# Two of layer 1's memory key products change places: from the head of layer 0's expert stage to the joint before latent attention

**Profile.** One profiled execution on the slowest core, in us unless ns is written; L12 is line 12 of the kernel. 1 busy time (PEld: TensorE's weight loads), 2 busy tenths in 40 slices (PEclk: granted clock), 3 DMA queues, 4 the chain that ended last, 5 costly groups with the idle time before them and its releaser, 6 DMA issues.

```text
span 1014.5 us, 12987 instructions
## 1 busy us (share of the span) xinstructions
PE 850.9 (84%) x5174; PEld 528.2 (52%) x5174; DVE 331.3 (33%) x801; ACT 183.9 (18%) x445; POOL 36.9 (4%) x69
## 2 busy tenths in 40 slices
PE   4999979999999876768876898989997678776775
PEld 4888554685468442343424466458646434342342
DVE  2899973212231221122122246120323122221123
ACT  3300022211211100011012336320221110100002
POOL 3100000000000000000000006300000000000000
PEclk9999989999979988899888998999996998988898
DMA  8796441406428999999998450044040999999993
GB/s 276 214 348 216 135 135 48 164 0 249 163 86 357 400 420 422 422 422 422 421 406 321 140 192 1 21 166 135 32 165 2 414 421 421 423 421 423 421 422 155
DMA packets 75376, 264.27 MB, mean 260 GB/s; under 512 B 9104, under 2 KB 34706, under 8 KB 50750
## 3 DMA queue, kind: packets, MB, share of 16 engines
q1 hardware_dynamic: 75134, 262.91, 66.7%
q10 hardware_dynamic: 192, 0.68, 0.2%
HBM read 262.53 MB, written 1.05 MB: 260 GB/s over the span
## 4 chain that ended last, share of the span: by engine, by line
PE 51%; DMA 30%; DVE 14%; issue 1%; ACT 1%; SPq 1%; POOL 1%; POOLq 0%; DVEq 0%; ACTq 0%
DMA ring<-in_moe_w_down_dram 15%; PE bank L1574 14%; DMA ring<-in_moe_w_up_dram 14%; DVE scratch L1171 9%; PE bank L1562 7%; PE bank L1754 6%; PE bank L1789 5%; PE bank L1734 2%; PE bank L1798 2%; PE bank L1896 2%; PE bank L1674 1%; PE bank L1869 1%; PE bank L1651 1%; PE bank L1813 1%; PE bank L1917 1%
## 5 line engine op out<-in xcount | busy, mean ns | idle before, releaser
L1754 PE MATMUL bank<-ring,scratch 128*32 128x256 f32 x2048 | 151.7, 421 | 50.4 <-DMA ring<-in_moe_w_up_dram 40.8
L1754 PEld LDWEIGHTS bank<-ring,scratch 128*32 128x32 f32 x2048 | 74.9, 121 | 125.4 <-DMA ring<-in_moe_w_up_dram 55.8
L1789 PE MATMUL bank<-ring,scratch 128*32 128x512 f32 x512 | 73.4, 725 | 47.7 <-DMA ring<-in_moe_w_down_dram 39.1
L1574 PE MATMUL bank<-ring,hT 128*128 128x512 f32 x256 | 110.6, 592 | 0.0
L1171 DVE SCALAR_TENSOR_TENSOR scratch<-scratch,prmT 128x256 f32<-128x256 f32 x232 | 93.1, 477 | 0.0
L807 ACT ACTIVATE scratch<-bank 128x512 f32<-128x512 f32 (+3 forms) x86 | 44.7, 521 | 237.8 <-PE bank L1789 110.6
L1574 PEld LDWEIGHTS bank<-ring,hT 128*128 128x128 f32 x256 | 48.6, 190 | 59.6 <-issue 58.8
L1364 DVE TENSOR_TENSOR scratch<-scratch,bank 128x256 f32<-128x256 f32 x16 | 6.7, 421 | 206.0 <-ACT scratch L961 135.7
L1734 PE MATMUL bank<-scratch,xhat 128*128 128x128 f32 x512 | 65.8, 291 | 4.6 <-DVE scratch L1340 4.6
L1734 PEld LDWEIGHTS bank<-scratch,xhat 128*128 128x128 f32 x512 | 63.9, 205 | 10.9 <-issue 10.9
L1789 PEld LDWEIGHTS bank<-ring,scratch 128*32 128x32 f32 x512 | 19.4, 129 | 89.9 <-issue 79.5
(11 more groups left out here) (210 smaller groups left out, 855.3 us busy)
## 6 DMA issues: line engine op xcount, KB each, us to landing
ring<-in_moe_w_gate_dram SPq DMA_DIRECT2D x64, 1024.0 KB, 17.3
ring<-in_moe_w_up_dram SPq DMA_DIRECT2D x64, 1024.0 KB, 19.0
ring<-in_moe_w_down_dram SPq DMA_DIRECT2D x64, 1024.0 KB, 17.9
ring<-in_xa_wkv_dram SPq DMA_DIRECT2D x16, 1024.0 KB, 12.3
ring<-in_conv_w_in_dram SPq DMA_DIRECT2D x8, 1024.0 KB, 11.9
ring<-in_xa_wq_dram SPq DMA_DIRECT2D x8, 1024.0 KB, 8.6
ring<-in_xa_wo_dram SPq DMA_DIRECT2D x8, 1024.0 KB, 5.2
ring<-in_conv_w_out_dram SPq DMA_DIRECT2D x4, 1024.0 KB, 6.3
```

The source lines that it names most:

```text
L1574: ins = mm(b[:, :], lhsT=src[:, k, t * P:(t + 1) * P], rhs=unit(u0 + k // 4, 4, HALF)[:, k % 4, :], start=(k == 0), stop=(k == KD - 1))
L1754: ins = mm(b[e * SLOTS:(e + 1) * SLOTS, half * FF:(half + 1) * FF], lhsT=xg[:, k, q * QUAD + e, :], rhs=w[e][:, k, :], start=(half == k == ...
L1789: ins = mm(bs[f][e * SLOTS:(e + 1) * SLOTS, :], lhsT=hmidT[:, c, e * SLOTS:(e + 1) * SLOTS], rhs=w[e][:, c, f * HALF:(f + 1) * HALF], star ...
```

**Timings so far.**

| what | value |
|---|---|
| median of 3 runs | 1009.77 us (1008.97 to 1011.32) |
| the profiled execution's own time | 1016.32 us |
| its span in the profile | 1014.5 us |
| mean granted TensorE clock | 0.922 of full speed |
| TensorE busy | 850.9 us (84%) |
| VectorE, ScalarE busy | 331.3 us (33%), 183.9 us (18%) |
| moved by DMA | 264.27 MB, mean 260 GB/s |
| chain that ended last | PE 51%, DMA 30%, DVE 14% |

**Reference program.**

```python
for i in range(2):
    hn = rms_norm(h, norm_mix[i])
    h = h + (conformer_conv(hn, ...) if i == 0 else mla(hn, ...))
    m = rms_norm(mem, norm_mem[i])
    h = h + mem_cross_attention(rms_norm(h, norm_xa[i]), m, xa_wq[i], xa_wkv[i], xa_wo[i])
    h = h + hierarchical_moe(rms_norm(h, norm_ffn[i]), ...)
# in mem_cross_attention: the keys hang on the memory alone, not on h
k, v = jnp.split(m @ wkv, 2, axis=-1)     # k: 256 x 1024, in four column blocks of 256
# in hierarchical_moe
for e in range(32):
    y = y + combine[:, e:e + 1] * ((silu(x @ w_gate[e]) * (x @ w_up[e])) @ w_down[e])
```

**Change tried.** Products 0 and 1 of layer 1's keys, with their two transfers and the copies of their results, leave the expert prologue and become ordinary tiles behind layer 0's expert stage, ahead of the transposes (`n4`) with which latent attention begins. Their units now lie in the ring behind the last expert unit and ahead of the down projection's. On ScalarE the two copies come after the two statistics of the norm and before its share of the `n4` copies.

```diff
-    U_LATE = U_MOE0 + len(FIRST_UNITS)
+    U_LATE = U_MOE0 + 3 * E
@@ tiles
         if l == 1:
+            for j in range(LATE_KEYS):
+                tiles.add(f"xk1_{j}", "act")
             for j in range(4):
                 tiles.add(f"n4_{j}", alt[j % 2])
@@ SyncE, sweep
-                late = [("key", j) for j in range(s.late)]
-                for i, what in enumerate(FIRST_UNITS + late + TURN_UNITS[:RING]):
-                    if what[0] == "key":
-                        by_channel(U_XK[1][what[1]], A["xa_wkv"][1], 256 * what[1])
-                        continue
+                for i, what in enumerate(FIRST_UNITS + TURN_UNITS[:RING]):
@@ SyncE
             moe(0)
+            for j in range(LATE_KEYS):
+                by_channel(U_XK[1][j], A["xa_wkv"][1], 256 * j)
             p_by_k(U_DOWN, A["mla_w_down"][0], 0, HALF)
@@ ScalarE, run_part
-                if pl.part == "prologue" and pl.repeat is None and pl.s.late:
-                    for j in range(LATE_KEYS):
-                        act.wait_ge(late_filled, j + 1)
-                        copy(xkT[1][:, 2 * j:2 * j + 2, :], banks[LATE_BANK + j][:, :].rearrange("p (a b) -> p a b", a=2)).then_inc(late_kept, 1)
@@ ScalarE
                 rms(4, h[:, t, :], t, xhat[:, t, :])
+            for j in range(LATE_KEYS):
+                keys(1, j)
             gained("n4", R_MIX + 1)
@@ TensorE, run_part, end of the prologue
-                    if s.late and pl.repeat is None:
-
-                        for j in range(LATE_KEYS):
-                            b = banks[LATE_BANK + j]
-                            wait_unit(pe, U_XK[1][j])
-                            w = unit(U_XK[1][j], KD, 256)
-                            for q in range(2):
-                                for k in range(KD):
-                                    ins = mm(b[:, q * T:(q + 1) * T], lhsT=w[:, k, q * P:(q + 1) * P], rhs=memT[1][:, k, :],
-                                             start=(k == 0), stop=(k == KD - 1))
-                            ins.then_inc(late_filled, 1)
```

More of the change, by code:

```diff
@@ L442, in trunk @@
             sem("route_diff"), sem("route_exp"), sem("assigned"), sem("routed"))
-        summed, late_filled, late_kept = sem("summed"), sem("late_filled"), sem("late_kept")
+        summed = sem("summed")
         stored = sem("stored")
@@ L455, in trunk @@
             a.landed, a.unit0, a.first_use = unit_landed, U_MOE[l], [0] * RING
-            a.late, b.late = LATE_KEYS if l == 0 else 0, 0
             b.sem = {x: sem(f"more_{x}{l}") for x in ("filled",) + OWNERS}
@@ L537, in trunk @@
             for j in range(4):
-                last_tile[U_XK[l][j]] = (late_filled, j + 1) if l == 1 and j < LATE_KEYS else f"xk{l}_{j}"
+                last_tile[U_XK[l][j]] = f"xk{l}_{j}"
             for f in range(NH):
@@ L560, in trunk @@
         for l in range(2):
-            behind = len(FIRST_UNITS) + sweeps[l][0].late
+            behind = len(FIRST_UNITS)
             for part, units, u0 in (("prologue", FIRST_UNITS, 0), ("epilogue", EPILOGUE_UNITS, behind + (TURNS - 1) * GU)):
@@ L565, in trunk @@
                     last_tile[U_MOE[l] + u0 + u] = used, count[0]
-        LATE_BANK = 3
         block = ctx.enter_context(nc.Block())
@@ L675, in sweep @@
             def sweep(s, repeat=None):
-                n1, first = len(FIRST_UNITS) + s.late, s.unit0
+                n1, first = len(FIRST_UNITS), s.unit0
                 if repeat is not None:
                     sp.wait_ge(s.sem["filled"], repeat * in_a_sweep["filled"] + s.base["filled"])
-                late = [("key", j) for j in range(s.late)]
-                for i, what in enumerate(FIRST_UNITS + late + TURN_UNITS[:RING]):
-                    if what[0] == "key":
-                        by_channel(U_XK[1][what[1]], A["xa_wkv"][1], 256 * what[1])
-                        continue
+                for i, what in enumerate(FIRST_UNITS + TURN_UNITS[:RING]):
                     if repeat is None:
@@ L1708, in run_part @@
                 s = pl.s
-                behind = len(FIRST_UNITS) + s.late
+                behind = len(FIRST_UNITS)
                 at = {"prologue": 0, "turn": behind, "epilogue": behind + (TURNS - 1) * GU}[pl.part]
```

**Effect.** The kernel now needs 0.89% more time.

| | before | with the change |
|---|---|---|
| median | 1011.18 us (6 runs, 1008.97 to 1012.79) | 1018.30 us (6 runs, 1017.21 to 1025.70) |
| ratio | | 1.0089, 95% interval 1.0059 to 1.0119 |
| profiled execution, own time | 1016.32 us | 1025.70 us |
| its span | 1014.5 us | 1024.0 us |
| mean granted TensorE clock | 0.922 | 0.916 |

The change makes the kernel slower: by 7.1 us from median to median, by 9.0 us by the ratio (0.0089 of 1011.18; the interval is 6.0 to 12.0 us), and by 9.5 us between the two profiled spans. The ratio is that of the means, 1020.07 us and 1011.04 us; two of the changed kernel's six runs, at 1023.7 and 1025.7 us, lift its mean above its median. Both profiled executions ran longer than their kernel's median, by 5.1 and 7.4 us.

What follows compares the result with a forecast made beforehand. The prediction took layer 0's expert stage as bound by weight transfers and the joint by TensorE's serial work. 13.98 - 5.0 - 1.4 = +7.6 us on 1009.77 gave 1017.3 us, range 1013.5 to 1020.0.

Steps and rivals of the forecast that it cites:

- The stage is bound by its transfers, and 2.10 MB less is worth 5.0 us.: Layer 0's expert stage: weight transfers at 422 GB/s set its time, so two 1024 KB key transfers fewer save 5.0 us.
- The products in the prologue cost only a dip of 1.4 us.: Expert prologue, 330 to 340 us: removing 13.98 us of hidden key products only fills the 361 GB/s dip, saving 1.4 us.
- At the joint nothing hides the products.: Between layer 0's last scatter and the down projection: the key products add their whole 13.98 us, their transfers not waited for.
- The gap of 8.14 us belongs to the branch over the second sweep: TensorE's idle after the last scatter: ended by its instruction flow, not data; it stays and the 13.98 us follow it.
- The rival: Joint: keys start right after the last scatter, cover its 8.14 us, cost 5.8 against 6.4 gained; within 0.2% had chance 0.08.
- the products' first microseconds run at a low clock, which the transposes behind them then get back: Joint: the slow start of the key products is made up by faster transposes, so no time was added for the clock.
- the sum: Whole kernel: 13.98 us lost at the joint, less 5.0 for transfers and 1.4 for the dip, +7.6 us on 1009.77.

**Why the direction was right, and where the size was short.**

The main cause: two key products that ran on TensorE while it waited for expert weights now run where nothing else does. The joint between layer 0's experts and latent attention (from the end of the last scatter, the expert stage's last matmul, to the first matmul of the down projection) grew from 11.52 to 27.38 us, 15.9 more, while the expert stage (from the end of the first gate and up products to that scatter) shrank by 6.5 us, from 223.41 to 216.93. Their difference, 9.4 us, is what the profiles show at the end (spans 1014.5 and 1024.0 us). The forecast was slower by 7.6 us, to 1017.3; measured were 1018.30 us against 1011.18, a ratio of 1.0089 or 9.0 us. The direction and the places of loss and gain held; the size of the loss at the joint was short by 1.9 us, 13.98 forecast and 15.9 measured.

**The stage is bound by its transfers, and 2.10 MB less is worth 5.0 us.** It held: the whole stage gained 6.5 us where 6.4 were forecast. With an eighth of the products but both transfers left in the old place, the stage took 222.28 us; with the transfers gone too, 216.93, so they were worth 5.4 us.

**The products in the prologue cost only a dip of 1.4 us.** It held: cutting them to an eighth gave 1.1 us, and the rate from 330 to 340 us went from 361 to 421 GB/s.

**At the joint nothing hides the products.** It held. With both transfers moved but only an eighth of the products, the joint took 14.92 us instead of 27.38. With the products computed twice it took 40.65 and the kernel 1031.79 us. The transfers, issued at 505.5 and 506.2 us, landed 18.7 us later (median of the two), ahead of the last scatter's end at 527.65, and were never waited for at the joint. Behind the joint nothing was lost either: 469.4 us before, 469.0 after.

**The gap of 8.14 us belongs to the branch over the second sweep (for experts with more than 32 tokens, not run here), and stays.** It held for where the change puts the products: 8.26 us, ahead of them. With TensorE's read of the token count and its branch left out the gap fell to 0.78 us, the joint to 16.96 and the kernel to 1008.38 us (ratio to before 0.9987, 0.9965 to 1.0008).

**The rival was that the products can fill the gap, for 1009.2 us.** It isn't what happened, but it is half true of another order. With the products ahead of the branch the gap behind them was 3.18 us instead of 8.26, the joint 21.42 us and the ratio 1.0039. The gap that is left is one 16 KB packet of instructions, from 542.90 to 544.00 us, 0.4 us behind the last product, and 1.7 us behind it. In the changed kernel such a packet came only 4.7 us after TensorE's last wait was released; that part is what the queued products covered.

**The step that failed: "the products' first microseconds run at a low clock, which the transposes behind them then get back".** The prediction therefore put down 13.98 us for the products and nothing for the clock. In the run they took 17.01 us, 3.03 more; the transposes gave back 1.47 (3.38 to 1.91). The two windows below show why. In the kernel before, the clock is low from the first transpose at 541.71 us until 544.7, 3.0 us of work:

```profile
544.20:544.70 0.50, 0.50 (x4) 0.50 (x3) 0.50 (x2) 0.16 (x1) 0.00 (x0) 0.51 1.06 389
544.70:545.20 0.50, 0.50 (x5) 0.29 (x4) 0.50 (x2) 0.50 (x2) 0.00 (x0) 1.00 1.16 410
```

In the changed kernel it is low from 535.91 until 541.9, 6.0 us of work (PEclk is the third figure from the end):

```profile
541.40:541.90 0.50, 0.50 (x2) 0.41 (x2) 0.00 (x0) 0.00 (x0) 0.00 (x0) 0.50 0.97 385
541.90:542.40 0.50, 0.50 (x4) 0.40 (x4) 0.00 (x0) 0.00 (x0) 0.00 (x0) 0.99 1.06 418
```

The two differ by 3.0 us of work at half clock, which costs 1.5 us. With 0.36 us of idle ahead of the down projection this is the 1.9 us by which the joint's 15.9 exceeds the 13.98 of the sum. The longer stretch doesn't rest on this pair of executions alone: with an eighth of the products behind the gap the low clock lasted over 5.1 us of work, with the products computed twice over 4.9, and in the kernel before with an eighth of the products in the prologue, where the transposes come first behind the gap, over 3.3. What decides this length no run shows. With the products ahead of the branch they ran at the full clock, in 14.08 us.

The Trainium skill, "Runtime: NRT & Kernel Launch", section "Instruction fetch mechanics", says that "Branching breaks sequential prefetch" and that a taken branch to a far target must first fetch its page by DMA. The second sweep isn't run, so TensorE jumps over it. The trace agrees: the gap is 8.26 us with the branch and 0.78 us without, and a 16 KB packet of instructions ends 1.6 us ahead of the first matmul behind it (533.07 to 534.29 us, matmul at 535.91). It doesn't name the packet's engine, and the 4.7 us between the release of TensorE's last wait and the packet have no such account. The Trainium skill, "TensorE: Matmul & The Clock Gate", section "Part 1: The HAM clock gate (the \"warmup\" mystery)", gives two levels, 1.2 and 2.4 GHz, with the low one after idling. The trace agrees: 0.50 and then 1.00 of full speed, behind a gap of 8.3 us.

What stays open is the exact size over many executions: medians give 7.1 us, the ratio 9.0, the profiled pair 9.5, and two of the changed kernel's six runs were at 1023.7 and 1025.7 us against 1017.2 to 1019.2 of the others. That the medians' 7.1 us lie near the forecast's 7.6 is luck in part: the 1.9 us that the sum left out at the joint stand in the profile.

**What to carry to other kernels.**

Work that depends on nothing nearby belongs where its engine waits for something else: here 14 us of TensorE cost 1.1 us inside a stage bound by transfers and 15.9 us at a joint where TensorE is the chain. An idle gap in the profile is a place for work only if the work can be issued before what causes the gap, and even then in part (8.26 us shrank to 3.18); a gap that ends by "issue" behind a branch isn't filled by work behind the same branch. When such work begins behind an idle stretch, price its first microseconds at half clock.

**What the runs showed of the hardware.**

- TensorE's read of the count and branch over a sweep that isn't run cost about 7.5 us from the release of its last wait to the next matmul (528.39 to 535.91 us in the changed kernel), with the DMA engines full at 380 GB/s. ScalarE passed its own read and branch over the same sweep with 0.64 us of idle time there (0.62 in the kernel before). Leaving out TensorE's shortened the joint by 10.4 us in the changed kernel and by 5.2 in the one before (11.52 to 6.28), where the wait for the normalised rows takes its place.
- With 14 us of matmuls queued ahead of the branch, only 3.18 us of the gap were left. In all six kernels with the branch the next matmul came 1.6 to 1.8 us after a 16 KB packet of instructions that took 1.1 to 1.2 us.
- The low clock (0.50 of full speed) lasted over different amounts of work behind gaps of 8.14 to 8.29 us: 3.0 and 3.3 us where the transposes came first, 6.0, 5.1 and 4.9 us where key products did. Gaps of 3.04 and 3.18 us also left the transposes at the low clock (3.44 and 3.48 us instead of 1.91); one of 0.78 us left the products at the full one (14.08 us).
